# Moving the attention-output transposes to the accumulator banks, and halving GpSimd's sum with negated exponents, in an eight-core decoder block on Trainium2

## The edit

Transposes in banks 3 and 4, a 256-column GpSimd sum, negated exponents.

The transposed attention outputs go into the bank from which the same query block was just divided out (3 or 4), and no longer take a place in the ring. The two places that next write that bank, the PV of the query block two later and the sums of the next head, wait for the copy to `attT` instead of the division. Only the last block of a head still counts as a user of bank 4 in the ring, since projections use that bank.

In the recurrence GpSimd adds only columns 256 to 511. VectorE does the other half itself, in one three-operand instruction that waits for nothing from GpSimd. All pieces of `st_t` change sign, the fill value too, and ScalarE's exponential takes scale -1.

```diff
@@ -378,8 +378,6 @@
                 users.append(("n", x_ - LAG))
         elif kind == "u":
             users.append(("u", 72 * h_ + x_))
-            if x_ in TR_AT:
-                users.append(("tr", 8 * h_ + TR_AT[x_]))
             if x_ in MASK_TR:
                 users.append(("mt", 2 * h_ + MASK_TR[x_]))
         else:
@@ -388,10 +386,9 @@
                 FOUR.add(users[-1])
             if x_ == 2 and h_ > 0:
                 users.append(("tr", 8 * h_ - 1))
-    users.append(("tr", 63))
     RB, LAST, seen = {}, {}, {0: None, 1: None, 2: None, 4: None}
     for i_, u_ in enumerate(users):
-        banks = [k_ for k_ in seen if k_ < 3 or u_ in FOUR]
+        banks = [4] if u_[0] == "tr" else [k_ for k_ in seen if k_ < 3 or u_ in FOUR]
         RB[u_] = min(banks, key=lambda k_: (users.index(seen[k_]) if seen[k_] else -1, k_))
         LAST[u_] = seen[RB[u_]]
         seen[RB[u_]] = u_
@@ -468,7 +465,7 @@
             if n >= 1:
                 pe.wait_ge(S["kq_ln"], n)
             if n >= 12 and n % 12 == 0:
-                pe.wait_ge(S["a_tm"], 8 * (n // 12) - 1)
+                pe.wait_ge(S["a_att"], 8 * (n // 12) - 1)
             pe.matmul(PS[3][:], ones_bf[:], sq3[n % 2], start=True, stop=True).then_inc(S["kq_ones"], 1)
 
         def v_job(h, x):
@@ -516,7 +513,7 @@
             P = PT[u % 6]
             O = PS[3 + s_ % 2]
             if n == 0 and s_ >= 2:
-                pe.wait_ge(S["a_tm"], gs - 1)
+                pe.wait_ge(S["a_att"], gs - 1)
             if ui == 0:
                 pe.wait_ge(S["v_out"], 8 * h + 8)
                 pe.wait_ge(S["g_gm"], h + 1)
@@ -538,7 +535,7 @@
                 mm.then_inc(S["a_pv"], 1)
 
         def tr(gs):
-            bank = ring("tr", gs)
+            bank = 3 + gs % 2
             pe.wait_ge(S["a_tm"], gs + 1)
             for qi in range(2):
                 mm = pe.transpose(out=psb(bank)[:, qi * 128:(qi + 1) * 128], in_=att_tm[gs % 2][:, qi, :],
@@ -797,7 +794,7 @@
         k = grp(j, s_, T_EX)
         if k >= 0:
             act.wait_ge(S["h_st"], 5 * k + 5)
-            act.activation(out=EX, in_=st_t, func=AF.Exp).then_inc(S["h_ex"], 1)
+            act.activation(out=EX, in_=st_t, func=AF.Exp, scale=-1.0).then_inc(S["h_ex"], 1)
         k = grp(j, s_, T_S2)
         if k >= 0:
             act.wait_ge(S["h_s1"], k + 1)
@@ -911,7 +908,7 @@
             h, s_ = gs // 8, gs % 8
             dve.wait_ge(S["a_tr"], gs + 1)
             dve.tensor_copy(out=attT[:, h, s_ * 256:(s_ + 1) * 256],
-                            in_=psb(RB[("tr", gs)])[:, 0:256]).then_inc(S["a_att"], 1)
+                            in_=psb(3 + gs % 2)[:, 0:256]).then_inc(S["a_att"], 1)
 
         dve.wait_ge(S["gB_in"], 16)
         for (h, kind, x), pend in zip(ITEMS, PEND2):
@@ -992,33 +989,32 @@
             dve.wait_ge(S["h_b"], 3 * k + 3)
             dve.tensor_scalar(out=bk9, in0=bc_t[:, 255:512:32], scalar1=lnoml[:, h:h + 1], scalar2=None,
                               op0=ALU.add).then_inc(S["h_sm"], 1)
-            dve.tensor_scalar(out=nb9, in0=bc_t[:, 255:512:32], scalar1=-1.0, scalar2=LNQS, op0=ALU.mult,
-                              op1=ALU.add).then_inc(S["h_sm"], 1)
+            dve.tensor_scalar(out=nb9, in0=bc_t[:, 255:512:32], scalar1=-LNQS, scalar2=None, op0=ALU.add).then_inc(S["h_sm"], 1)
         k = grp(j, s_, T_ST)
         if k >= 0:
             dve.wait_ge(S["h_sm"], 2 * k + 2)
             dve.tensor_tensor(out=st_t[:, 768:1024].rearrange("p (c t) -> p c t", c=4),
                               in0=nb9[:, 1:8:2].unsqueeze(2).broadcast_to([128, 4, 64]),
                               in1=bc_t[:, 256:512].rearrange("p (c t) -> p c t", c=4),
-                              op=ALU.add).then_inc(S["h_st"], 1)
+                              op=ALU.subtract).then_inc(S["h_st"], 1)
         nk2 = nk_t[:, 256:512].rearrange("p (c t) -> p c t", c=2)
         k = grp(j, s_, T_ST + 1)
         if k >= 0:
+            dve.scalar_tensor_tensor(out=st_t[:, 0:256], in0=nk_t[:, 0:256], scalar=bk9[:, 0:1], in1=bc_t[:, 0:256],
+                                     op0=ALU.subtract, op1=ALU.add).then_inc(S["h_st"], 1)
+        k = grp(j, s_, T_ST + 2)
+        if k >= 0:
             dve.wait_ge(S["h_nk"], k + 1)
-            dve.tensor_tensor(out=st_t[:, 0:256], in0=bk9[:, 0:1].broadcast_to([128, 256]), in1=nk_t[:, 0:256],
-                              op=ALU.subtract).then_inc(S["h_st"], 1)
-        k = grp(j, s_, T_ST + 2)
-        if k >= 0:
             dve.tensor_tensor(out=st_t[:, 256:512].rearrange("p (c t) -> p c t", c=2),
-                              in0=bk9[:, 4:9:4].unsqueeze(2).broadcast_to([128, 2, 128]), in1=nk2,
+                              in0=nk2, in1=bk9[:, 4:9:4].unsqueeze(2).broadcast_to([128, 2, 128]),
                               op=ALU.subtract).then_inc(S["h_st"], 1)
             dve.tensor_tensor(out=st_t[:, 512:768].rearrange("p (c t) -> p c t", c=2),
-                              in0=bk9[:, 3:8:4].unsqueeze(2).broadcast_to([128, 2, 128]), in1=nk2,
+                              in0=nk2, in1=bk9[:, 3:8:4].unsqueeze(2).broadcast_to([128, 2, 128]),
                               op=ALU.subtract).then_inc(S["h_st"], 1)
         k = grp(j, s_, T_ST + 3)
         if k >= 0:
             dve.tensor_tensor(out=st_t[:, 1024:1280].rearrange("p (c t) -> p c t", c=2)[:, :, 0:64],
-                              in0=bk9[:, 1:6:4].unsqueeze(2).broadcast_to([128, 2, 64]), in1=nk2[:, :, 0:64],
+                              in0=nk2[:, :, 0:64], in1=bk9[:, 1:6:4].unsqueeze(2).broadcast_to([128, 2, 64]),
                               op=ALU.subtract).then_inc(S["h_st"], 1)
         k = grp(j, s_, T_QE)
         if k >= 0:
@@ -1091,7 +1087,7 @@
         k = grp(j, s_, T_NK)
         if k >= 0:
             pool.wait_ge(S["h_sm"], 2 * k + 2)
-            pool.tensor_tensor(out=nk_t, in0=nk_t, in1=bc_t, op=ALU.add).then_inc(S["h_nk"], 1)
+            pool.tensor_tensor(out=nk_t[:, 256:512], in0=nk_t[:, 256:512], in1=bc_t[:, 256:512], op=ALU.add).then_inc(S["h_nk"], 1)
         k = grp(j, s_, T_OH)
         if k >= 0:
             pool.wait_ge(S["h_m1"], k + 1)
@@ -1148,7 +1144,7 @@
         pool.wait_ge(S["h_const"], 1)
         pool.affine_select(out=tri, in_=tri, pattern=[[1, 128]], compare_op=ALU.is_ge, fill=0.0, base=0,
                            channel_multiplier=-1).then_inc(S["h_const"], 1)
-        pool.memset(st_t[:, 1024:1280], -1.0e30).then_inc(S["h_const"], 1)
+        pool.memset(st_t[:, 1024:1280], 1.0e30).then_inc(S["h_const"], 1)
         att.upto(4 + LAG)
         pool.dma_start(out=Wq, in_=w_cols(C_AQ, 0)).then_inc(S["wq_in"], 16)
         pool.wait_ge(S["c_in"], 16)
```

More of the change, by code:

```diff
@@ L1006, in dve_step @@
         if k >= 0:
-            dve.wait_ge(S["h_nk"], k + 1)
-            dve.tensor_tensor(out=st_t[:, 0:256], in0=bk9[:, 0:1].broadcast_to([128, 256]), in1=nk_t[:, 0:256],
-                              op=ALU.subtract).then_inc(S["h_st"], 1)
+            dve.scalar_tensor_tensor(out=st_t[:, 0:256], in0=nk_t[:, 0:256], scalar=bk9[:, 0:1], in1=bc_t[:, 0:256],
+                                     op0=ALU.subtract, op1=ALU.add).then_inc(S["h_st"], 1)
         k = grp(j, s_, T_ST + 2)
         if k >= 0:
+            dve.wait_ge(S["h_nk"], k + 1)
             dve.tensor_tensor(out=st_t[:, 256:512].rearrange("p (c t) -> p c t", c=2),
-                              in0=bk9[:, 4:9:4].unsqueeze(2).broadcast_to([128, 2, 128]), in1=nk2,
+                              in0=nk2, in1=bk9[:, 4:9:4].unsqueeze(2).broadcast_to([128, 2, 128]),
                               op=ALU.subtract).then_inc(S["h_st"], 1)
             dve.tensor_tensor(out=st_t[:, 512:768].rearrange("p (c t) -> p c t", c=2),
-                              in0=bk9[:, 3:8:4].unsqueeze(2).broadcast_to([128, 2, 128]), in1=nk2,
+                              in0=nk2, in1=bk9[:, 3:8:4].unsqueeze(2).broadcast_to([128, 2, 128]),
                               op=ALU.subtract).then_inc(S["h_st"], 1)
```

## The computation

```python
def hgrn2_mix(q, f_logit, i, g, lb, out_gain):
    ...
    f = lb + (1.0 - lb) * jax.nn.sigmoid(z)
    log_f = jnp.log(f)
    k = (1.0 - lb) * jax.nn.sigmoid(-z)
    ...
    def step(state, inp):
        q_, k_, v_, lf_ = inp
        b = jnp.cumsum(lf_, axis=2)
        o_inter = jnp.einsum('bhtk,bhkv->bhtv', q_ * jnp.exp(b), state)
        diff = b[:, :, :, None, :] - b[:, :, None, :, :]
        decay = jnp.exp(jnp.where(causal[:, :, None], diff, -jnp.inf))
        attn = jnp.einsum('bhtk,bhsk,bhtsk->bhts', q_, k_, decay)
        o = o_inter + jnp.einsum('bhts,bhsv->bhtv', attn, v_)
        b_last = b[:, :, -1:, :]
        k_dec = k_ * jnp.exp(b_last - b)
        ...

def moba_attention(q, k, v, rel_table):
    # each query: its own block (causal) and the top 3 past blocks by q . mean(k)
    ...
        p = jax.nn.softmax(logits, axis=-1)
        ...
        return (jnp.einsum('bhqs,bhsd->bhqd', p_own, vo)
                + jnp.einsum('bhqjs,bhqjsd->bhqd', p_past, vs))
```

## The kernel as it stood

| What | Before |
|---|---|
| Time, median of 3 executions | 1964.16 us (1963.5 to 1965.34) |
| Profiled execution, its time | 1965.6 us |
| Its span on the slowest core, and over all cores | 1963.9 us; 1951.8 to 1963.9 us |
| TensorE busy | 1794.9 us (91%) |
| VectorE busy | 1102.8 us (56%) |
| ScalarE busy | 1035.8 us (53%) |
| GpSimd busy | 466.3 us (24%) |
| Window 300 to 500 us: TensorE, VectorE, ScalarE, GpSimd busy | 181.76, 156.52, 156.56, 56.44 of 200 us |
| Window 900 to 1100 us: the same | 184.01, 150.67, 151.77, 55.94 of 200 us |
| Window 1400 to 1960 us: the same | 551.76, 189.37, 91.47, 60.27 of 560 us |

### Profiler output for the unedited kernel

One profiled execution on the slowest core, in us unless ns is written; L12 is line 12 of the kernel. 1 busy time (PEld: TensorE's weight loads), 2 busy tenths in 40 slices (PEclk: granted clock), 3 DMA queues, 4 the chain that ended last, 5 costly groups with the idle time before them and its releaser, 6 DMA issues.

```text
span 1963.9 us, 45426 instructions; the slowest of 8 cores (1951.8 to 1963.9 us)
## 1 busy us (share of the span) xinstructions
PE 1794.9 (91%) x15232; PEld 1135.1 (58%) x15232; DVE 1102.8 (56%) x2692; ACT 1035.8 (53%) x2012; POOL 466.3 (24%) x662
## 2 busy tenths in 40 slices
PE   3667898998998989998989988999999999999999
PEld 2445766767766767777667675444444444444444
DVE  2567967868768668678588684111245433443111
ACT  4777867878777778688687784111134111111000
POOL 3332322322322323223123223322231111110000
PEclk9889999999999999999999998999999999999999
DMA  9423503403412323034033126424296765430333
GB/s 214 119 65 45 80 2 59 66 7 69 51 20 67 40 36 77 13 59 66 2 69 56 14 72 96 43 24 42 22 218 181 98 77 60 43 33 10 109 107 107
DMA packets 199743, 129.67 MB, mean 66 GB/s; under 512 B 143872, under 2 KB 181856, under 8 KB 199520
## 3 DMA queue, kind: packets, MB, share of 16 engines
q0 software_dynamic: 143984, 42.48, 21.4%
q1 hardware_dynamic: 55536, 84.30, 14.9%
HBM read 152.19 MB, written 17.02 MB: 86 GB/s over the span
## 4 chain that ended last, share of the span: by engine, by line
PE 67%; DVE 10%; issue 7%; DMA 7%; ACT 5%; POOL 3%; DVEq 0%; SPq 0%; ACTq 0%; POOLq 0%
PE ps L1393 8%; PE ps L1398 8%; PE ps L1417 8%; PE ps L457 5%; PE ps L482 5%; PE ps L595 3%; PE ps L649 3%; PE ps L1216 3%; PE ps L1220 3%; DMA arena<-w_in 3%; PE ps L1229 3%; PE ps L1224 3%; PE ps L535 2%; PE ps L463 2%; DVE arena L883 2%
## 5 line engine op out<-in xcount | busy, mean ns | idle before, releaser
L725 ACT ACTIVATE arena<-ps 128x512 bf16<-128x512 f32 (+1 forms) x560 | 307.5, 590 | 68.3 <-PE ps L510 51.5
L535 PE MATMUL ps<-arena 128*128 128x129 bf16 x2240 | 219.6, 222 | 3.3 <-DVE arena L896 1.5
L883 DVE TENSOR_TENSOR arena<-arena 128x512 bf16<-128x512 bf16 x480 | 203.4, 446 | 23.5 <-DMA arena<-mask_d 17.0
L506 PE MATMUL ps<-arena 128*128 128x256 bf16 x576 | 156.4, 273 | 35.5 <-DVE attT L913 15.3
L1427 ACT ACTIVATE arena<-ps 128x512 f32<-128x512 f32 x88 | 52.4, 597 | 247.8 <-PE ps L1393 247.8
L535 PEld LDWEIGHTS ps<-arena 128*128 128x128 bf16 x2240 | 169.9, 99 | 22.9 <-issue 7.3
L1089 POOL TENSOR_SCALAR arena<-arena 128x128 bf16<-128x128 f32 x256 | 107.6, 437 | 292.4 <-DVE arena L976 249.0
L1393 PE MATMUL ps<-hT,arena 128*128 128x512 bf16 x704 | 167.7, 381 | 3.3 <-DVE ohgT L1438 3.3
L1398 PE MATMUL ps<-hT,arena 128*128 128x512 bf16 x704 | 166.6, 380 | 0.0
L1094 POOL TENSOR_TENSOR arena<-arena 128x512 f32<-128x512 f32 x64 | 96.1, 1502 | 237.5 <-DVE arena L995 237.5
L457 PE MATMUL ps<-hT,arena 128*128 128x512 bf16 x512 | 130.4, 402 | 21.3 <-ACT hT L707 11.7
(11 more groups left out here) (186 smaller groups left out, 3479.8 us busy)
## 6 DMA issues: line engine op xcount, KB each, us to landing
arena<-mask_d SPq DMA_DIRECT2D x240, 128.0 KB, 3.2
arena<-w_in POOLq DMA_DIRECT2D x72, 256.0 KB, 7.3
attT<-x_seq SPq DMA_DIRECT2D x16, 512.0 KB, 4.7
ohgT<-x_seq SPq DMA_DIRECT2D x16, 512.0 KB, 4.1
hT<-x_seq SPq DMA_DIRECT2D x16, 512.0 KB, 10.1
out<-hT SPq DMA_DIRECT2D x16, 512.0 KB, 8.5
hT<-out SPq DMA_DIRECT2D x32, 256.0 KB, 2.6
out<-hT SPq DMA_DIRECT2D x32, 256.0 KB, 2.1
```

Source lines behind the costliest of these rows:

```text
L506: pe.matmul(PS[bank][:, 0:256], ka, QT[:, q0:q0 + 256], start=True, stop=True)
L535: mm = pe.matmul(O[:, qi * 130:qi * 130 + 129], P[:, c:c + 128], Vaug[:, 2 * n + r_, 0:129], start=(n == 0 and r_ == 0 and qi == 0), stop= ...
L725: act.activation(out=PT[u % 6][:, 0:w], in_=PS[RB[("u", u)]][:, 0:w], func=AF.Exp).then_inc(S["a_exp"], 1)
L883: dve.tensor_tensor(out=P, in0=P, in1=mask_in[:, c % NCHUNK, i % 2, :].unsqueeze(1).broadcast_to([128, 2, 256]), op=ALU.mult).then_inc(S[" ...
```

## A guess before measuring

TensorE, busy 92% of the first stage's windows, was taken to set the pace, so only its idle time could be won. 1964 - 10 (banks) - 5 (recurrence) = 1949 us, range 1940 to 1960 us.

## Timing with the edit

The kernel now needs 0.7% less time.

The ratio of the time after to the time before is 0.993, with a 95% interval of 0.9911 to 0.9949: 13.7 us of 1964.16, which lands at about 1950 us. The plain median of the executions after, 1956.59 us, includes some in which one die ran at a lower granted clock, and the ratio leaves those out. The profiled execution took 1948.43 us; its cores span 1929.5 to 1946.6 us, against 1951.8 to 1963.9 us before, so all eight became shorter than the shortest before.

What follows compares the result with a forecast made beforehand.

Steps and rivals of the forecast that it cites:

- 10 us for the banks: QK matmuls in the first stage: of 15.3 us waiting for the transposed output's copy, 10 us won.
- 5 us for the recurrence: TensorE's waits for copied keys (7.3 us) and the recurrence's exponentials (6.3 us): 5 of 13.6 us won.
- the first half of the bank's mechanism: QK matmuls: with transposes in banks 3 and 4, nobody near waits for the copy; 15.3 us over 21 waits before.
- a third of the 15.3 us comes back at the exponentials: QK, freed of copy waits, next meets the exponential of three units before; a third of 15.3 us returns there.
- the next writers come a whole query block later: Banks 3 and 4: their next writers come so late that nobody near waits for the copy; no separate size given.
- The relief of VectorE: Recurrence: nearly all 28.3 us waiting for GpSimd's sum goes, three-operand form costs 3.6 us; VectorE some 22 us earlier.
- which part of it TensorE sees: TensorE gains only where it waits behind the recurrence chain, for copied keys and exponentials: 5 of 13.6 us.
- The feared other side: All copy waits become exponential waits, VectorE's three-operand form costs up to 0.2 us more: about 1970 us; chance of slower 0.07.

## Looking back

### Why the prediction was right in its sum, and which terms were mis-sized

**The main cause.** More than half of TensorE's waits in the first stage, 40 of 73 us from 160 to 1,180 us (mean of eight cores), were for VectorE, which came late to work that TensorE or its PSUM banks needed. The change took some of this off at two places. Transposes out of the QK ring, alone, gave a ratio of 0.9962 (0.9946 to 0.9977) and 8.0 us off the mean span of the cores. GpSimd's sum over half the columns, alone, gave 0.9944 (0.9928 to 0.9959) and 11.3 us. Together TensorE's idle time from 160 us to the merge fell from 88.2 to 72.6 us, the merge (the end of the first stage) started at 1183.2 instead of 1203.6 us, and the kernel took 0.993 of the time before.

**The sum was right.** The prediction was 1949 us, by 10 us for the banks and 5 us for the recurrence; the ratio gives about 1950 us. The direction held, and so did the first half of the bank's mechanism: QK's wait for the copy went to zero. But the two terms were mis-sized, in opposite directions, and that their sum came out so near is partly luck. The parts alone gave 8.0 + 11.3 = 19.3 us where 15 were forecast, and of these the whole change showed 13.7 us in the first comparison and 17.1 us off the mean span (1958.1 to 1941.0 us) in a second one.

**The banks: 10 us forecast, 8.0 us measured alone.** The step "a third of the 15.3 us comes back at the exponentials" was wrong in its place. With the banks alone, QK's wait for the exponentials fell from 10.8 to 3.9 us (mean of eight cores), since a transpose no longer takes one of the ring's three places. The trace of the kernel before shows this: from unit 20 of a head on, all places but one at which QK stood over 0.3 us (sum over the heads, mean of eight cores) lie one to three units behind a transpose: units 20, 22, 28, 30, 39, 40, 50, 52, 64 and 66, behind transposes at 19, 27, 37, 49 and 63. With the banks alone QK no longer stood there; the one left, unit 56, stayed. What came back stood elsewhere: PV now waits 5.3 us for the copy, and TensorE's waits elsewhere grew by 1 to 3 us each. The step "the next writers come a whole query block later" overlooked that early query blocks are short. The third block has its first PV at unit 11 of a head, and the copy out of that bank stands at unit 10 of VectorE's order. With only those transposes left in the ring the PV wait went to zero, QK waited 5.0 us for the copy instead and 2.4 us more for the exponentials, and the mean span changed by 1.0 us, about the standard error of the difference. For this one copy, then, it is the lateness that costs, in either bank.

**The recurrence: 5 us forecast, 11.3 us measured alone.** The relief of VectorE was sized about right: 22 us forecast (28.3 less 3.6 is 24.7; what the rest was kept back for is not said), 20.7 us by the trace (wait 28.3 us to almost nothing, the piece ahead of the sum 586 to 495 ns, the three-operand form 626 ns for a 419 ns subtraction). The failed step was which part of it TensorE sees. The prediction counted only TensorE's two waits directly behind this chain, for the copied keys and for the recurrence's exponentials, and 5 us of their 13.6. These waits did not fall at all (4.6 to 5.4 and 5.6 to 6.2 us with the recurrence part alone, mean of eight cores). VectorE works in one fixed order, so what stands behind the relieved pieces could come earlier: with the banks left as they were, QK's wait for the attention copy fell from 13.9 to 8.2 us and TensorE's idle time by 10.1 us.

**Why less GpSimd work counts, and not the removed wait alone.** When GpSimd added the spared columns into a spare tile after the needed half, VectorE waited only 0.7 us for it, and the ratio was 0.999 (0.9976 to 1.0005) instead of 0.9944. VectorE's pieces beside the second sum became longer, 415 to 528 ns and 626 to 706 ns. With the spare sum first, the wait partly came back (11 us) and the ratio was 1.0002. The longer pieces are waits too, which no view calls a wait. In the kernel before, the piece ahead of the wait took over 600 ns 89 times of 512 (64 groups on eight cores), 881 to 1505 ns; each of the 89 began while GpSimd's sum ran and ended 0.28 us after it, and none of the others took over 427 ns. So the recurrence's gain needs the columns to be gone from GpSimd; hiding the wait is not enough.

**What stays open.** Whether the two parts overlap. The product of the two single ratios is 0.9906; the whole change gave 0.993 (0.9911 to 0.9949) and, in another comparison, 0.9905 (0.9889 to 0.9921). The traces point to overlap, in single profiled executions: the merge moved 11.9 and 15.7 us by the parts, and 20.4 and 16.9 us in two profiles of the whole. They share at least one wait, QK's for the copy. Nor is it settled whether the kernel with the spare sum after the needed half kept anything of the 5.3 us by which VectorE's pieces and wait are shorter there than before; its ratio allows up to 4.7 us. And only 15.6 us of the merge's 20.4 are TensorE's idle time. The other 4.8 us are busy time between 160 us and the merge (955.4 to 950.6 us); no run shows why that fell.

**The feared other side** was that all copy waits turn into waits for exponentials and that the three-operand form costs up to 0.2 us more. The second came true in size (617 ns against 419 in the whole change): the form itself took 475 ns with no sum of GpSimd's beside it, near the forecast's 476, and up to 962 ns where it had to stand behind one. The first did not come true: with the whole change QK's wait for the exponentials fell from 10.8 to 4.5 us.

### What to carry to other kernels

Where an engine works in a fixed order, price a relief by all that stands behind it on that engine, not by the rows next to it: here the wait that fell was another branch's copy. When a wait for GpSimd is to be taken away, look at the lengths of VectorE's instructions beside GpSimd's work as well; giving VectorE half the columns gained more than hiding the wait could. And a transpose in a short ring of banks costs the ring a place, beside the wait for its copy.

### What the runs showed of the hardware

One subtraction on VectorE over 256 columns, two SBUF inputs, is either short or much longer, by what GpSimd does beside it. The line of each kernel's trace gives minimum, median and maximum in ns. In the kernel before, the piece that runs beside the 512-column sum, and the next one, which waits until that sum is done:

```profile
L1000 DVE TENSOR_TENSOR arena<-arena x64: 403/424/1501, 55.7 to 1189.7; 128x256 f32<-128x256 f32 x64
```

```profile
L1008 DVE TENSOR_TENSOR arena<-arena x64: 405/418/427, 57.5 to 1191.3; 128x256 f32<-128x256 f32 x64
```

The same piece after the change, beside the 256-column sum, and the piece behind the wait in the kernel in which GpSimd adds the spared columns after the needed half, now beside a sum of its own:

```profile
L996 DVE TENSOR_TENSOR arena<-arena x64: 402/424/959, 57.7 to 1173.4; 128x256 f32<-128x256 f32 x64
```

```profile
L1014 DVE TENSOR_TENSOR arena<-arena x64: 407/416/950, 61.0 to 1190.8; 128x256 f32<-128x256 f32 x64
```

The excess over the median is at most 1077 ns beside a sum of 1502 ns, and 535 ns beside one of 954 ns. That fits an instruction that is held until GpSimd's ends, rather than one that runs at a lower rate throughout. Two groups of the kernel before show both sides (start and length in us). Here GpSimd begins first, and VectorE ends 0.29 us after it:

```profile
332.10 1.30 POOL L1094 TENSOR_TENSOR arena<-arena 128x512 f32<-128x512 f32 x1 [4.80 <-DVE arena L995]
332.19 1.50 DVE L1000 TENSOR_TENSOR arena<-arena 128x256 f32<-128x256 f32 x1
```

Here VectorE begins first and keeps its length, and GpSimd's sum takes 1.51 us:

```profile
396.89 0.42 DVE L1000 TENSOR_TENSOR arena<-arena 128x256 f32<-128x256 f32 x1
396.93 1.51 POOL L1094 TENSOR_TENSOR arena<-arena 128x512 f32<-128x512 f32 x1 [5.10 <-DVE arena L995]
```

Followed instance by instance on all eight cores, every long one is of the first kind: in the kernel before 89 of 512, after the change 81 of 512, and each ended 279 to 288 ns after the sum beside it. The Trainium skill says in "SBUF — State Buffer", section "Who interferes with whom", that a VectorE instruction with two SBUF inputs contends with a GpSimd instruction that reads SBUF, and calls the port pair that the two share an exclusive lock. By that rule, the trace agrees: 427 ns at most when GpSimd's sum is over, up to 1501 ns beside it.

Half the columns did not take GpSimd half the time: 954 ns against 1502, by the means. A part of both means is time in which GpSimd's sum ran beside VectorE's work. The sums with no VectorE instruction beside them took 1260 to 1273 ns over 512 columns (23 of them) and 717 to 727 ns over 256 (24), which is about 544 ns for 256 columns and some 180 ns that remain.
